# The row pitch of the matmul source buffers in a four-mixer, four-FFN float32 kernel

**Profiler page.** The page is one execution under the profiler, slowest core; times in us unless marked ns, Lnnn a source line. Parts: engine busy times, 40 slices in busy tenths (PEclk is TensorE's granted clock), DMA queues, the critical chain, the costliest instruction groups (busy, mean ns, idle before and its releaser), DMA issues.

```text
span 2981.8 us, 50428 instructions
## 1 busy us (share of the span) xinstructions
PE 2917.4 (98%) x19731; PEld 2542.7 (85%) x19731; DVE 1849.7 (62%) x2724; ACT 1131.3 (38%) x1953; POOL 485.5 (16%) x518
## 2 busy tenths in 40 slices
PE   8999899999999999999999999999999999999998
PEld 8997799999998888989897777888887777788886
DVE  7964777665655556857476665444468776544444
ACT  4245634322245665322244333222243554432223
POOL 4401214200012333410001001000034221100001
PEclk9999999999999999999999999999999999999999
DMA  3221023222232111322333322233233200133322
GB/s 135 89 92 50 23 64 91 87 92 89 88 103 75 45 50 57 95 90 90 93 105 105 99 87 84 94 93 97 92 94 94 71 12 2 50 93 92 99 92 85
DMA packets 71089, 241.21 MB, mean 81 GB/s; under 512 B 8336, under 2 KB 13456, under 8 KB 70928
## 3 DMA queue, kind: packets, MB, share of 16 engines
q1 hardware_dynamic: 69648, 234.75, 25.4%
q0 software_dynamic: 1280, 4.20, 0.5%
HBM read 231.51 MB, written 2.10 MB: 78 GB/s over the span
## 4 chain that ended last, share of the span: by engine, by line
PE 86%; DVE 8%; issue 3%; ACT 2%; DVEq 0%; DMA 0%; POOL 0%; SPq 0%; ACTq 0%
PE ps L274 49%; PE ps L303 23%; DVE conv_acc L350 2%; PE ps L1492 1%; PE ps L1446 1%; PE ps L1478 1%; PE ps L1472 1%; DVE w_low L233 1%; DVE conv_in L337 1%; PE ps L1872 1%; PE ps L1905 1%; PE ps L2285 1%; PE ps L848 1%; PE ps L1889 1%; DVE conv_acc L347 0%
## 5 line engine op out<-in xcount | busy, mean ns | idle before, releaser
L274 PE MATMUL ps<-x_hi,w_high 128*128 128x264 f32 (+2 forms) x2712 | 705.1, 318 | 13.6 <-DVE x_lo L369 12.0
L274 PE MATMUL ps<-x_lo,w_high 128*128 128x264 f32 (+2 forms) x2712 | 702.2, 317 | 0.0
L274 PE MATMUL ps<-x_hi,w_low 128*128 128x264 f32 (+2 forms) x2712 | 700.6, 316 | 0.0
L228 ACT ACTIVATE w_high<-w_raw 128x1024 fp32r<-128x1024 f32 x426 | 446.7, 1050 | 415.1 <-DMA w_raw<-in_slabs 414.9
L233 DVE TENSOR_TENSOR w_low<-w_raw,w_high 128x1024 fp32r<-128x1024 f32 x346 | 434.1, 1255 | 192.4 <-ACT w_high L228 192.3
L274 PEld LDWEIGHTS ps<-x_hi,w_high 128*128 128x128 f32 x2712 | 448.3, 189 | 56.2 <-issue 10.8
L274 PEld LDWEIGHTS ps<-x_lo,w_high 128*128 128x128 f32 x2712 | 447.8, 189 | 34.1 <-issue 1.0
L274 PEld LDWEIGHTS ps<-x_hi,w_low 128*128 128x128 f32 x2712 | 448.5, 190 | 33.1
L350 DVE SCALAR_TENSOR_TENSOR conv_acc<-conv_in,par,conv_acc 128x528 f32<-128x528 f32 (+1 forms) x320 | 368.6, 1152 | 46.7 <-DVE conv_acc L347 3.7
L385 DVE TENSOR_TENSOR h<-ps,h 128x512 f32<-128x512 f32 (+1 forms) x120 | 83.3, 694 | 296.1 <-PE ps L274 201.3
L453 POOL TENSOR_TENSOR sqa<-sqa,rvar 128x512 f32<-128x512 f32 (+2 forms) x31 | 42.4, 1368 | 1364.7 <-ACT rvar L445 1363.4
(11 more groups left out here) (470 smaller groups left out, 4466.3 us busy)
## 6 DMA issues: line engine op xcount, KB each, us to landing
w_raw<-in_slabs SPq DMA_DIRECT2D x426, 512.0 KB, 3.5
rel_bias<-in_rel POOLq DMA_DIRECT2D x16, 256.0 KB, 2.8
h<-in_x SPq DMA_DIRECT2D x4, 528.0 KB, 6.8
out_y<-h SPq DMA_DIRECT2D x8, 256.0 KB, 2.1
sb_q_swap<-mix_x SPq DMA_DIRECT2D x16, 100.0 KB, 2.2
rel_k_swap<-mix_x SPq DMA_DIRECT2D x16, 96.0 KB, 2.8
mix_b<-mix_x SPq DMA_DIRECT2D x16, 64.0 KB, 2.1
rel_q_swap<-mix_x SPq DMA_DIRECT2D x16, 64.0 KB, 2.4
```

The source lines that it names most:

```text
L228: act.activation(w_high[:, n % RING, :], w_raw[:, n % RING, :], ACT.Copy).then_inc(S("w_hi"), 1)
L274: mm = pe.matmul(ps[:, 2 * tslot + k, 0:n], w, a[:, kb, c:c + n], start=first, stop=fin)
```

**Old kernel.**

| | before |
|---|---|
| median of 3 runs | 2989.0 us (2984.79 to 2991.82) |
| span of the profiled execution | 2981.8 us |
| its mean granted TensorE clock | 0.995 |
| busy: PE / PEld / DVE / ACT / POOL | 98% / 85% / 62% / 38% / 16% |
| chain that ended last, by engine | PE 86%, DVE 8%, issue 3%, ACT 2% |
| chain that ended last, the slab products | L274 49%, L303 23% |
| DMA queue q0 (software), all of it `rel_bias` | 1280 packets, 4.20 MB, 0.5% |

**Computes.**

```python
# first block
h = concat([meta_tokens, x])                       # 528 x 1024
h = h + ssd_mixer(rmsnorm(h), ...)                 # w_in 1024 x 5152, w_out 2048 x 1024
h = h + conv_ffn(rmsnorm(h), ...)                  # 1024 -> 5632, conv of 3, silu gate, 2816 -> 1024
k, v = rmsnorm(h) @ w_kv;  q = rmsnorm(h) @ w_q
h = h + stick_breaking_attention(q, k, v) @ w_o
h = h + conv_ffn(rmsnorm(h), ...)
x = rmsnorm(h)[:, 16:]                             # 512 x 1024
# second block
x = x + chunked_rel_attention(rmsnorm(x), ...)     # w_qkv 1024 x 3072, w_o 1024 x 1024
x = x + squared_relu_mlp(rmsnorm(x), ...)          # 1024 -> 4096 -> 1024
x = x + gated_deltanet(rmsnorm(x), ...)            # w_in 1024 x 4112, w_o 1024 x 1024
x = x + squared_relu_mlp(rmsnorm(x), ...)
y = rmsnorm(x)
```

**Change tried.** The high and low source buffers are placed with rows of 576 floats (2304 bytes), of which the first 528 are used; the four buffers that are lent out of `mid_hi` and `mid_lo` follow the same pitch. `hg_lo`, `o_hi` and `o_lo`, which lie in `mix_x`, keep 2112 bytes. The four buffers grow by 4 x 8 x 192 = 6144 bytes per partition, and the scratch that is set aside for dynamic DMA is 8192 bytes in place of 16384, so what is placed behind them starts 2048 bytes lower. No instruction is added or removed.

```diff
+ROW = 576
...
-        xh, A0 = place("x_hi", [P, KT, LA], F32R)
-        xl, _ = place("x_lo", [P, KT, LA], F32R)
-        A_SIZE = 2 * KT * LA * 4
+        def padded(name, n, dt=F32, at=None):
+
+            t, at = place(name, [P, n, ROW], dt, at)
+            return t[:, :, 0:LA], at
+
+        xh, A0 = padded("x_hi", KT, F32R)
+        xl, _ = padded("x_lo", KT, F32R)
+        A_SIZE = 2 * KT * ROW * 4
...
-        mh, M0 = place("mid_hi", [P, KT, LA], F32R)
-        ml, M1 = place("mid_lo", [P, KT, LA], F32R)
+        mh, M0 = padded("mid_hi", KT, F32R)
+        ml, M1 = padded("mid_lo", KT, F32R)
...
-        z_t = sb("z_t", XT, LA, at=M0)
+        z_t, _ = padded("z_t", XT, at=M0)
...
-        hg_hi = sb("hg_hi", XT, LA, dt=F32R, at=M0)
+        hg_hi, _ = padded("hg_hi", XT, F32R, M0)
...
-        v_tmp = sb("v_tmp", KT, LA, at=M0)
-        zd_t = sb("zd_t", KT, LA, at=M1)
+        v_tmp, _ = padded("v_tmp", KT, at=M0)
+        zd_t, _ = padded("zd_t", KT, at=M1)
...
-    nc = bacc.Bacc("TRN2", target_bir_lowering=False, num_devices=1)
+    nc = bacc.Bacc("TRN2", target_bir_lowering=False, num_devices=1, dynamic_dma_scratch_size=8192)
```

**Outcome.** Faster: a run takes 1.1% less time than it did.

| | before | after |
|---|---|---|
| median | 2986.9 us (2983.98 to 2991.82, 4 runs) | 2954.6 us (2953.62 to 2955.95, 4 runs) |
| ratio | | 0.989, 95% interval 0.9877 to 0.9902 |
| span of the profiled execution | 2981.8 us | 2953.7 us |
| PE busy | 2917.4 us | 2881.6 us |
| mean granted clock | 0.995 | 0.993 |

The change took 32.3 us off the timed median, 1.1%. Both traces hold 50,428 instructions, 19,731 of them matmuls in the same order, so the two can be laid side by side.

What follows compares the result with a forecast made beforehand. The prediction took TensorE, 98% busy, to bound the kernel; streaming and scratch gave nothing and VectorE and ScalarE writes lay off the path, so the median of before less a little gave 2987 us, range 2958 to 2998 us.

Steps and rivals of the forecast that it cites:

- TensorE bounds the kernel: Where the change acts, TensorE was taken as busy for 98% of the span, with almost no idle before large slab-product groups.
- the change can only act through the pace at which it streams rows: No instruction added or removed; only where TensorE's moving rows start shifts, so only its streaming pace could change.
- a smaller scratch does nothing: Software queue's 4.20 MB, 0.5% of DMA time, is loaded ahead of its use: nothing.
- The pace is steady: Slab products on TensorE: 512-column matmuls start every 231.7 ns, first blocks 0.69 and 0.70 us apart, despite differing row offsets.
- nothing from the streaming: Matmuls reading x or mid, about 13,750 taking 2260 us: the new row starts were to change their time by nothing.
- the same paces with a pitch of 2304 bytes: Slab products were to keep 231.7 ns for 512 columns and 122.5 ns for 264 at the new pitch.
- The rival that the prediction named for a faster kernel: Slab matmuls: new pitch avoids a quarter of their time beyond streaming columns, 51 us, for 2938 us; faster by over 0.2%: 0.33.
- that excess: A matmul's time over what its columns need at 2.4 GHz: 18 ns over 213.3 for 512 columns, 12.5 over 110 for 264.
- The rival for a slower kernel: Slab matmuls: row and weight reads collide, about 3010 us; slower by over 0.2% had 0.17.

**Why the prediction was wrong.**

**The main cause.** The kernel takes 32.3 us less (2986.9 to 2954.6, ratio 0.989) because, at a pitch of 2304 bytes, every row that TensorE moves starts at the same place on a grid of 256 bytes as the weights do. A matmul of 512 columns then starts every 226.7 ns and not every 231.7; one of 264 columns every 120.0 and not every 122.4. That the offset between row and weights is what counts is shown by two kernels. With the weights alone moved by 128 bytes in the changed kernel, rows untouched, it was 232.8 ns and 2995.3 us; with rows and weights moved by 128 bytes together, it was 226.7 ns and 2950.5 us.

**That TensorE bounds the kernel, and that the change can only act through the pace at which it streams rows, was right.** PE was busy for 98% before and after, nothing else changed in count, and the matmuls whose rows moved account for 35.5 us less from start to start.

**That a smaller scratch does nothing was right.** Halving it alone gave 2987.2 us, ratio 0.9997.

**The step that failed: "The pace is steady", and from it "nothing from the streaming".** The prediction argued that each block of a slab (its three matmuls) reads another row, that the rows start at different offsets, and that the blocks would not be equally far apart if the start of a row mattered. They were not equally far apart. The term that it put at nothing measured 35.5 us. The prediction read distances of 0.69 and 0.70 us off a timeline rounded to 0.01 us and called them equal. To the nanosecond the four blocks of the kernel before took 690.0, 698.5, 696.5 and 695.0 ns, again and again, with the same period as the offset of the rows; only the two of a slab that had no offset to their weights stood out. A spread of 8.5 ns in 695 is 1.2%, which is the size of the whole effect (1.1%), so the resolution of the reading could not decide the question. From there "the same paces with a pitch of 2304 bytes" did not follow.

**A second gap in the same step: it compared rows of one mixed pattern with each other.** Even the best block, 690.0 ns, was slower than the 680.0 ns that every block takes when all rows have that offset. With x at a pitch of 2176 bytes the rows alternate between the offsets 0 and 128. With all rows at 0 a matmul of 512 columns took 226.7 ns, with all at 128 it took 232.4, and the alternation took 232.2, well above the mean of the two, 229.6. So a row's cost depends on its neighbours too, and no row within the old pattern shows what a steady one costs.

**The rival that the prediction named for a faster kernel had the right kind of mechanism and too large a size.** "Part of that excess is a cost of a row that the new pitch avoids, the same for all old rows" was priced at 4.6 and 3.1 ns a matmul, 51 us together. In slabs without a wait it measured 5.0 ns for 512 columns and 2.4 for 264 (1.4 for 258). Over the whole trace it was (10.3 + 11.2) / 5352 = 4.0 ns for 512 columns and (9.5 + 2.5 + 2.0) / 8400 = 1.7 ns for the shorter ones. It was not the same for all old rows. The rival for a slower kernel, "a collision between row and weight reads" at about 3010 us, named the pair of addresses that turned out to count, but the change put them right and not wrong; with the weights moved off by 128 bytes the kernel took 2995.3 us.

**The range** ended at 2958 us, and the time came out 3.4 us below. The prices of both rivals, 2938 and 3010 us, lay outside it, although a kernel faster by over 0.2% had been given 0.33.

**What was given back.** In the profiled executions the gain of 35.5 us shrank to 28.1 from span to span. Most of the difference went in the delta-rule mixer, where the same matmuls took 173.3 us for 167.7 at a mean granted clock of 0.93 for 0.97 (part of the stretch at 1.2 GHz). A lower clock there does not need the new pitch: with the scratch alone halved and the rows as before, the same matmuls took 170.3 us at 0.95. Nor does it come with every layout that is not the old one: with pitches of 2176 and 2368 bytes it was 167.7 us at 0.97. With rows and weights moved together it was 170.0 us at 0.95. With one profile of each kernel, whether the change adds to the loss stays open. The profiled execution of the kernel before was also one of its quickest, at a clock of 0.995 where its timed runs had 0.992 to 0.995; the timed medians differ by 32.3 us.

**What stays open.** The traces show that the load of the next weights runs while the rows of a matmul are streamed, here in the changed kernel (PEld is the load):

```profile
2000.41 0.39 PE L280 MATMUL ps<-x_hi,w_high 128*128 128x512 f32 x1
2000.41 0.19 PEld L280 LDWEIGHTS ps<-x_lo,w_high 128*128 128x128 f32 x1
2000.64 0.39 PE L280 MATMUL ps<-x_lo,w_high 128*128 128x512 f32 x1
2000.64 0.19 PEld L280 LDWEIGHTS ps<-x_hi,w_low 128*128 128x128 f32 x1
```

So the two reads can meet in the memory, and the offset between them matters. That they collide there is argued from this, not shown. Why an offset of 64 bytes costs less (228.9 ns) than one of 128 (232.4) is open too. The offset is also not the whole of it: with the weights alone moved by 128 bytes, one execution ran at 232.4 ns between 1850 and 2629 us and at 233.3 from 2635 us on, with no address changed. And in the changed kernel the second matmul of a pair still begins 1056 bytes (264 columns) or 1032 bytes (258) into its row, 32 or 8 bytes off the grid; what that costs was not tried. The Trainium skill, SBUF — State Buffer, section "Who interferes with whom", gives TensorE two independent read ports, one for the moving operand and one for the weights, and says that "PE and ACT never wait on anyone". By that rule moving the weights alone by 128 bytes would change nothing. It took 226.7 ns to 232.8 ns and 2954.6 us to 2995.3 us; the measurement decides: here the pace of the matmuls does depend on how the addresses of the two reads lie to each other.

**What to carry to other kernels.**

Where TensorE is busy all the time with fp32r matmuls, give the moving operand's rows a pitch that is a multiple of 256 bytes and the same offset on that grid as the weights: it costs 192 bytes a row here and gave 1.1%. One of the two is not enough, since a pitch of 2304 bytes with the weights 128 bytes off took 2995.3 us, more than the old layout. And before a trace is read as "steady", compare the rounding of the view with the size of the effect: 5 ns in 232 is invisible in steps of 10 ns, and plain over 24 or 96 matmuls.

**What the runs showed of the hardware.**

- The time of a 128x128 fp32r matmul depends on the offset between its rows and the weights: with 512 columns 226.7 ns at 0 bytes, 228.9 at 64, 232.4 to 233.3 at 128, on a grid of 256 bytes, with the granted clock at 1.00. With 264 columns it is 120.0, 122.0 and 122.4 to 123.1 ns, by the offset of the row. That the grid is one of 256 bytes is read from the old layout: its rows step by 64 bytes, and the block times repeat after four.
- It does not depend on where the pair lies: 226.7 ns at either of two places 128 bytes apart. Nor does it depend on an address 8192 bytes lower, or on the distance from the high to the low buffer (16896 or 18432 bytes, both 231.7 ns at the old pitch).
- The rows around a row count as well: alternating between 0 and 128 bytes took 232.2 ns, where the mean of the two steady layouts is 229.6.
- At its best the pace is 226.7 ns for 512 columns and 120.0 ns for 264. Counted in cycles of 2.4 GHz that is 544 and 288, which is 32 and 24 more than there are columns; at 231.7 ns it was 556.
